# Turning B and K token-major on VectorE instead of TensorE in an RWKV-7 recurrence

### What is the reference?

```
def step(S, inp):
    r_t, w_t, k_t, v_t, a_t, b_t = inp
    sa = jnp.einsum('bhij,bhj->bhi', S, a_t)
    S = S * w_t[:, :, None, :] + sa[..., None] * b_t[:, :, None, :] + v_t[..., None] * k_t[:, :, None, :]
    return S, jnp.einsum('bhij,bhj->bhi', S, r_t)
_, y = lax.scan(step, jnp.zeros((B, H, N, N), f32), seq)
```

### Which lines change?

B and K are turned by VectorE: sixteen transposes a round, each of 32 partitions by 8 x 32 elements, written straight to the token-major buffers. They stand in four pieces of four: B on either side of the decay operands before level 4, K on either side of the masks of A before level 5. TensorE's products for B and K and ScalarE's copies of them are gone. V is turned as before. Waits that named those copies or products name others.

```diff
--- before.py
+++ after.py
@@ -1071,11 +1071,12 @@
             i_dve = Steps(sem("start_dve"), ["A0", "A1", "K0", "K1", "X0", "X1"])
             i_pool = Steps(sem("start_pool"), ["XTm", "XT"] + [f"N{l}" for l in levels])
             l_pe = Steps(sem("levels_pe"), ["U2_0", "U2_1", "T2_0", "T2_1", "U3_0", "U3_1", "T3_0", "T3_1", "U4_0", "U4_1",
-                                            "Vt", "Bt", "T4_0", "T4_1", "Kt", "U5_0", "U5_1", "T5_0", "T5_1",
+                                            "Vt", "T4_0", "T4_1", "U5_0", "U5_1", "T5_0", "T5_1",
                                             "U6_0", "U6_1", "T6_0", "T6_1"])
-            l_act = Steps(sem("levels_act"), ["U2_0", "U2_1", "U3_0", "U3_1", "U4_0", "U4_1", "Vt", "Bt", "Kt",
+            l_act = Steps(sem("levels_act"), ["U2_0", "U2_1", "U3_0", "U3_1", "U4_0", "U4_1", "Vt",
                                               "U5_0", "U5_1", "U6_0", "U6_1"])
             l_dve = Steps(sem("levels_dve"), [f"{q}{l}_{f}" for l, f in halves2 for q in ("T", "X") if q == "T" or l < 6])
+            t_dve = Steps(sem("turned_dve"), ["Bt", "Kt"])
             s_pe = Steps(sem("state_pe"), ["R0", "R1", "SA0", "SA1", "Y0", "Y1"])
             n_pe = Steps(sem("next_state_pe"), ["S0", "S1"])
             s_act = Steps(sem("state_act"), ["R0", "R1", "SA0", "SA1", "Y0", "Y1"])
@@ -1094,7 +1095,7 @@
             m0 = CST["strictT"][0]
             masks = cst[:, m0:m0 + 2 * CH].unsqueeze(1).to_broadcast([P, PAIRS // 2, 2 * CH])
             BANK = {"U": (0, 1), "T": (2, 3), "A": (4, 5), "Y": (4, 5), "K": (6, 7), "R": (6, 7), "SA": (6, 7),
-                    "S": (6, 7), "Vt": 6, "Bt": 7, "Kt": 6}
+                    "S": (6, 7), "Vt": 6}
 
             def bank(n, f):
                 return psum[:, BANK[n][f], 0:N // 2].rearrange("p (q t) -> p q t", q=PAIRS // 2)
@@ -1167,7 +1168,8 @@
                 def scores_k(m):
                     after(e, o_dve, "kt", m)
                     for f in range(2):
-                        after(e, l_act, "Kt" if f == 0 else "Bt", m - 1)
+                        after(e, l_act, "Vt", m - 1)
+                        after(e, s_dve, "S1", m - 2)
                         scores("K", m, f, kt[m % 2])
 
                 def up(l, n):
@@ -1207,7 +1209,7 @@
                         product(bank("SA", f), f, (XT[i % 2], R)).then_inc(s_pe.sem, s_pe.step(f"SA{f}"))
 
                 def state_s(i):
-                    after(e, l_act, "Kt", i)
+                    after(e, t_dve, "Kt", i)
                     for f in range(2):
                         after(e, s_act, f"SA{f}", i)
                         product(bank("S", f), f, (Kt, Vt), (Bt, SA)).then_inc(n_pe.sem, n_pe.step(f"S{f}"))
@@ -1242,10 +1244,7 @@
                     if n == 0:
                         after(e, i_dve, "K1", 0)
                     turn("Vt", chunk(v_all, n), n)
-                    turn("Bt", bn[n % 2], n)
                     across(4, n)
-                    after(e, l_act, "Vt", n)
-                    turn("Kt", kt[n % 2], n)
                     if m < NRC:
                         scores_a(m)
                     up(5, n)
@@ -1312,8 +1311,6 @@
                         copy_state("Y", chunk(y_all, i), i)
                     copy_u(4, n)
                     turned("Vt", Vt, n)
-                    turned("Bt", Bt, n)
-                    turned("Kt", Kt, n)
                     copy_u(5, n)
                     copy_u(6, n)
                 copy_state("R", R, LAST)
@@ -1331,7 +1328,7 @@
                     e.tensor_tensor(dst, chunk(src, m), by, ALU.mult).then_inc(o_dve.sem, o_dve.step(n))
 
                 def inverse_operands(m):
-                    after(e, l_pe, "Kt", m - 2)
+                    after(e, i_pe, "K1", m - 2)
                     operand("bn", m)
                     operand("kt", m)
 
@@ -1367,6 +1364,16 @@
                                 x = xt[p0:p0 + 32, :, 32:64]
                                 ins = e.tensor_tensor(x, x, bank("T", f)[p0:p0 + 32, :, 32:64], ALU.add)
                             ins.then_inc(l_dve.sem, l_dve.step(f"T{l}_{f}"))
+
+                def turn(name, dst, src, part):
+
+                    for g in (2 * part, 2 * part + 1):
+                        for b in range(2):
+                            to = 64 * (g // 2) + 32 * b
+                            ins = e.transpose(dst[to:to + 32, :, 32 * (g % 2):32 * (g % 2) + 32],
+                                              src[32 * g:32 * g + 32, :, 32 * b:32 * b + 32])
+                    if part:
+                        ins.then_inc(t_dve.sem, t_dve.step(name))
 
                 def state(i):
                     for f in range(2):
@@ -1395,11 +1402,15 @@
                     grow(3, n)
                     if i >= 0:
                         state(i)
+                    turn("Bt", Bt, bn[n % 2], 0)
                     if m < NRC:
                         decay_operands(m)
+                    turn("Bt", Bt, bn[n % 2], 1)
                     grow(4, n)
+                    turn("Kt", Kt, kt[n % 2], 0)
                     if m < NRC:
                         masked("A", bs, m)
+                    turn("Kt", Kt, kt[n % 2], 1)
                     grow(5, n)
                     if m < NRC:
                         masked("K", ks, m)
```

### Where does the old version spend its time?

How to read it: one execution, slowest core, us unless ns; L and a number is a source line. 1 busy time by engine, 2 the same in 40 slices (tenths; PEclk the granted TensorE clock), 3 DMA queues, 4 the chain that set the end, 5 groups by cost and what they waited for, 6 DMA issues and landing times.

```text
span 2532.1 us, 53807 instructions
## 1 busy us (share of the span) xinstructions
PE 2303.2 (91%) x23412; PEld 1947.5 (77%) x23412; DVE 1181.5 (47%) x1418; ACT 732.4 (29%) x1030; POOL 195.8 (8%) x196
## 2 busy tenths in 40 slices
PE   7999996988799989799999799999888888899996
PEld 5888884776698865588888678888767557788885
DVE  4444327775555544644443454442453435544423
ACT  3222214642233321332222232231221323322321
POOL 0000000193223200000000000000021100000000
PEclk9999998989799996899999999999998668999998
DMA  3222312121000000322232122223031002122330
GB/s 144 94 90 103 115 62 74 63 69 50 2 4 3 4 18 25 113 100 92 92 123 92 50 84 99 95 107 115 25 84 51 1 0 92 69 100 101 118 111 33
DMA packets 28907, 181.52 MB, mean 72 GB/s; under 512 B 3456, under 2 KB 3584, under 8 KB 13168
## 3 DMA queue, kind: packets, MB, share of 16 engines
q1 hardware_dynamic: 27936, 178.30, 19.9%
q0 software_dynamic: 848, 1.37, 0.3%
HBM read 175.36 MB, written 4.30 MB: 71 GB/s over the span
## 4 chain that ended last, share of the span: by engine, by line
PE 84%; DVE 12%; ACT 2%; issue 1%; POOL 0%; DMA 0%; DVEq 0%; ACTq 0%; SPq 0%; POOLq 0%
PE psum L260 66%; PE psum L1133 6%; DVE arena L298 2%; PE psum L1868 1%; PE psum L1867 1%; PE psum L1124 1%; DVE arena L409 1%; PE psum L284 1%; PE psum L334 1%; PE psum L1834 1%; PE psum L1454 1%; DVE arena L367 1%; PE psum L1157 1%; PE psum L1723 1%; DVE h L413 1%
## 5 line engine op out<-in xcount | busy, mean ns | idle before, releaser
L260 PE MATMUL psum<-x,split 128*128 128x264 f16 (+1 forms) x10224 | 1162.3, 277 | 53.7 <-DVE x L373 40.6
L260 PEld LDWEIGHTS psum<-x,split 128*128 128x128 f16 x10224 | 1003.6, 99 | 214.3 <-issue 36.1
L260 PE MATMUL psum<-arena,split 128*128 128x264 f16 (+2 forms) x5136 | 583.0, 277 | 25.0 <-DVE arena L655 18.3
L260 PEld LDWEIGHTS psum<-arena,split 128*128 128x128 f16 (+1 forms) x5136 | 504.2, 98 | 103.6 <-issue 17.4
L216 DVE SCALAR_TENSOR_TENSOR split<-stage,split 128x2048 f16<-128x2048 f32 (+2 forms) x176 | 378.0, 2148 | 155.9 <-ACT split L210 154.0
L210 ACT ACTIVATE split<-stage 128x2048 f16<-128x2048 f32 (+2 forms) x176 | 306.4, 1742 | 96.4 <-PE psum L260 84.3
L515 DVE SCALAR_TENSOR_TENSOR arena<-psum,arena 128x528 f32<-128x528 f32 (+1 forms) x88 | 61.9, 704 | 356.0 <-ACT arena L502 356.0
L502 ACT ACTIVATE arena<-psum 128x528 f32<-128x528 f32 (+1 forms) x88 | 53.5, 608 | 501.2 <-PE psum L260 501.2
L436 ACT ACTIVATE arena<-arena 128x528 f32 (+3 forms) x48 | 30.6, 638 | 441.1 <-DVE arena L447 408.4
L447 DVE TENSOR_SCALAR arena<-psum 128x528 f32 (+3 forms) x40 | 28.2, 705 | 268.2 <-PE psum L260 268.2
L527 DVE TENSOR_TENSOR arena<-arena 128x528 f32 (+3 forms) x88 | 62.0, 705 | 88.4 <-ACT arena L505 88.4
(11 more groups left out here) (198 smaller groups left out, 1958.6 us busy)
## 6 DMA issues: line engine op xcount, KB each, us to landing
stage<-in_w_gu SPq DMA_DIRECT2D x88, 1024.0 KB, 4.8
stage<-in_w_down SPq DMA_DIRECT2D x32, 1408.0 KB, 6.0
stage<-in_w_rkv SPq DMA_DIRECT2D x24, 512.0 KB, 3.5
stage<-in_w_out SPq DMA_DIRECT2D x8, 512.0 KB, 3.7
stage<-in_w_q SPq DMA_DIRECT2D x8, 512.0 KB, 3.8
stage<-in_w_o SPq DMA_DIRECT2D x8, 512.0 KB, 3.5
h<-in_xT SPq DMA_DIRECT2D x4, 528.0 KB, 5.5
h_spill<-h SPq DMA_DIRECT2D x1, 2112.0 KB, 6.4
```

The source lines that it names most:

```text
L260: last = pe.matmul(psum[0:lhs.shape[1], b, 0:n], lhs, xs(xp, k, a, n), start=(k == 0 and wp == 0 and xp == 0), stop=(k == tiles - 1 and wp ...
```

### How fast was the old version?

| what | value |
|---|---|
| time, median of 3 runs (range) | 2535.38 us (2534.81 to 2535.52) |
| the profiled execution, time and span | 2533.9 us, 2532.1 us |
| mean granted TensorE clock | 0.928 |
| TensorE busy over the span | 2303.2 us (91%) |
| VectorE busy over the span | 1181.5 us (47%) |
| ScalarE busy over the span | 732.4 us (29%) |
| share of line 1133 in the chain that ended last | 6% |

### What did the forecast say?

TensorE was taken to bound the loop, with VectorE setting level 5's start after the change. Likely 0.7 us in eight full rounds, about 6 us, and 1 us in the last: 2535.4 + 7 = 2542 us, range 2530 to 2556.

### Did it help?

Slower: a run takes 0.71% more time than it did.

| what | before | after |
|---|---|---|
| time, median | 2535.10 us | 2552.52 us (2551.20 to 2554.36) |
| ratio, 95% interval | | 1.0071 (1.0059 to 1.0084) |
| the profiled execution, time and span | 2533.9 us, 2532.1 us | 2554.36 us, 2552.6 us |
| TensorE / VectorE / ScalarE busy | 2303.2 / 1181.5 / 732.4 us | 2302.1 / 1241.6 / 722.2 us |
| TensorE / VectorE share of the chain that ended last | 84% / 12% | 79% / 16% |

The kernel became 17.4 us slower. A round is counted from the first transpose of one round to that of the next; it grew by 2.33 us, and eight times that is 18.6 us, so the loss lies in the rounds. The six rounds are not alike after the change: they take 28.96 to 30.66 us, where all six before take 27.37 or 27.38 us.

The account below looks back on a forecast made before the run.

Parts of the forecast that it names:

- TensorE bounds the loop, and loses 1.87 us a round: Recurrence loop: TensorE busy 24.57 of 27 us; two turns of 0.93 us go, over nine rounds 17 us.
- The idle of VectorE is used up, and VectorE sets when level 5 starts: State update to level 5: sixteen transposes fill 5.11 us of idle; level 5 starts 0.4 to 1.7 us later each round.
- The transposes issue 0.35 us apart, as the only back-to-back pair does: VectorE's new 32-partition transposes: pitch about 0.35 us, from the loop's one pair, 0.77 us with a mean of 0.42 us.
- the 5.5 to 6.8 us that were written down: VectorE, sixteen transposes a round: 5.5 us at the 0.35 us pitch, 6.8 us at the full duration.
- the delay of 0.7 us a round: Start of level 5, paid through to the next round: likely 0.7 us in each of eight full rounds, about 6 us.
- the 1.7 us written down for transposes that do not overlap: Start of level 5: 1.7 us later than before if the transposes cost their full duration, 0.4 us at the low pitch.
- The clock lies in the upper end of the range: TensorE in the loop: granted clock, 0.94 before, may fall; no size given, left to the range's upper end.
- The reason given, more waiting: TensorE before level 6: its saved 1.87 us turns into waiting, which may lower its granted clock; no size given.
- The way to a faster kernel, 0.25 us a transpose: VectorE's transposes at 0.25 us fit the idle; TensorE saves 1 us a round, 2526 us; faster by over 0.2%: 0.15.

### Why was the prediction right in direction and range, and short in size?

Predicted were 2542 us, 2530 to 2556; measured 2552.5 us, so the loss was 17.4 us where 7 us were forecast.

The main cause of the loss: VectorE's sixteen transposes take 7.1 us of a round, in a stretch where VectorE had 5.1 us of idle, and from there to the end of the round it is the path. The level-5 add comes 1.73 us later after the state update than before (11.86 against 10.13 us). Of the 2.33 us by which a round grew, about 1.63 us are VectorE's and up to 0.70 us go with TensorE's clock: with the removed products put back into TensorE's idle time, their results unread, the clock returned to 0.94 and a round took 29.01 us, against 29.71 us changed and 27.38 us before.

- *TensorE bounds the loop, and loses 1.87 us a round.* Right, though less came through. With the transposes left out altogether (the turning of B and K missing) the kernel took 2521.18 us against 2532.77 us before on that chip. A round shortened by 1.21 us, not 1.87; the granted clock in the rounds was 0.89 in place of 0.94, and the rounds of that kernel ran from 25.60 us at 0.91 to 26.71 us at 0.88.
- *The idle of VectorE is used up, and VectorE sets when level 5 starts.* Right. After the change its timeline has no idle from the state update to level 5, and TensorE waits 2.35 us for the level-5 transpose, 0.53 us before. From the level-5 add to the next round's first transpose it took 3.98 us before and 4.12 us after, so the delay is paid each round, as was said. Moving K's eight transposes into VectorE's wait for level 2 brought the kernel back to 2532.33 us.
- *The transposes issue 0.35 us apart, as the only back-to-back pair does.* This step failed. The pair has 128 partitions throughout; the new pieces change the quarter of partitions at each step and start 0.44 us apart. So sixteen cost 7.1 us, above both ends of the 5.5 to 6.8 us that were written down, and the delay of 0.7 us a round that was taken as likely measured 1.73 us at the level-5 add, about the 1.7 us written down for transposes that do not overlap. 7.1 - 5.1 would give 2.0 us; 0.15 us of gap ahead of the decay operands, used up as well, and 0.09 us by which the two masks of A now overlap make up the difference. With four other forms of transpose in the same places, only one of which changes quarters, the sixteen took 5.8 us and the one run 2532.54 us, its rounds 27.35 us: at nearly the forecast step there was no loss at all. With the blocks of B and K in turn, so that every second step keeps its quarters, a piece of four took 1.54 us and the kernel 2548.39 us against 2555.07 us on the same chip.
- *The clock lies in the upper end of the range.* It belonged in the sum. TensorE's granted clock in the rounds fell from 0.94 to 0.89, and 0.70 us a round is 5.6 us in eight rounds, about a third of the loss; by the medians with the products put back it is about 4 us. The reason given, more waiting, is not shown: with the four other forms TensorE waited 1.21 us before level 6 and the clock was 0.94, with no transposes it waited 0.53 us, as before, and the clock was 0.89. What lowers it stays open.
- *The way to a faster kernel, 0.25 us a transpose.* It did not occur: 0.33 us is the shortest step of any form that was tried.

That the measured time still fell into the range owes something to chance: the range reached up to the delay of transposes that do not overlap at all, which was written down without the reason that made it come true, and it left room for the clock without a number.

The kernel before held a hint: its level-6 adds, of 32 partitions, alternate between two quarters, and four of them with a mean of 0.28 us fill 1.17 us, so they do not overlap, while in the state update, on 128 partitions, the add behind a product of 0.43 us starts 0.35 us after it (781.97 to 782.32 us). The section "Two Vector instructions with no wait between them" of the Trainium skill's page "VectorE: DVE Perf Modes" gives a model for it: an instruction with an input or output that starts in another quarter than the first input or the output of the last instruction that read or wrote the same memory is held until all earlier ones have finished. The traces agree: 0.45 us a step with a change of quarter, as long as one transpose lasts (0.435 us in the median), and 0.33 us without, where one lasts 0.39 us or more.

### What carries over to other kernels?

Work moved to an engine that looks idle must be set against the idle in front of each instruction that others wait for, gap by gap: eight transposes of 3.6 us in front of a gap of 1.9 us overran it by 1.7 us, although a later gap was free. Price an instruction by the distance to its successor in the same pattern of partitions, not by a pair of another shape; and order 32-partition instructions so that neighbours stay in one quarter. Where a change moves work or waits of TensorE in such a loop, read its granted clock round by round before counting the whole saving: here rounds of one kernel with the same work took 28.32 us at 0.92 and 29.72 us at 0.84.

### What did the runs show of the hardware?

Transposes of 256 float32 elements a partition start about 0.33 us apart, whether they cover 128 or 32 partitions and whether the elements are contiguous or in eight runs of 32; where each changes the quarter of partitions, 0.45 us apart. TensorE's granted clock differed between kernels with the same TensorE work, 1.87 us of products less in a round of 27 us: over six rounds it was 0.89 in the changed kernel and 0.89 without the transposes, but 0.95 with K's transposes moved and 0.94 with the four other forms. With products put back into the wait before level 6, their results unread, it was 0.94. So the amount of work alone does not set it; what does was not found.
